# Memory rows' sums of squares behind the first high tiles, and two of four sets of turned memory rows copied by ScalarE

### What is the reference?

```python
def _rmsnorm(x, g):
    xf = x.astype(jnp.float32)
    y = xf * lax.rsqrt(jnp.mean(xf * xf, axis=-1, keepdims=True) + RMS_EPS)
    return (y * g.astype(jnp.float32)).astype(x.dtype)

def _mem_kv(mem, g, w_k, w_v):
    n, m, _ = mem.shape
    hm = _rmsnorm(mem, g)                      # mem: 1 x 256 x 2048
    return ((hm @ w_k).reshape(n, m, MEM_HEADS, MEM_HEAD_DIM),   # w: 2048 x 512
            (hm @ w_v).reshape(n, m, MEM_HEADS, MEM_HEAD_DIM))

mkv = [_mem_kv(mem_prompt, norm_mem_kv[l], mem_w_k[l], mem_w_v[l]) for l in range(DEPTH)]
```

### What does the change do?

The sums of squares of the two memory rows' tiles go from the head of ScalarE's program to behind its 16 first high tiles. VectorE's work on them (`diagonals(0)`) goes behind all its low tiles, and TensorE's statistics matmul from behind the first block of `memv0` to behind the fourth. ScalarE copies the second and the fourth set of turned rows: the second before its first weight split, the fourth behind the second high tile and the second half of the first weight block. VectorE waits for either copy where it made it before.

```diff
@@ scalar engine
-            eng.wait_ge(zeros_ready, 1)
-            for c in range(2):
-                rows_sum(("mem", c), c)
+            def memory_turned(g, c, j):
+                eng.wait_ge(turned, g + 1)
+                eng.wait_ge(acc_free, g)
+                src = acc[:, 2 * (g % 2):2 * (g % 2) + 2, :].rearrange("p b (s c) -> p (b s) c", c=P)
+                nc.scalar.copy(memT[:, 8 * j:8 * j + 8, c * P:(c + 1) * P], src).then_inc(acc_free, 1)
+
+            memory_turned(G0["memload0"] + 1, 0, 1)
             at[0] = 1
             hi_half(0, 0)
             eng.wait_ge(acc_free, G0["xload"] + 1)
...
                 high_x("memkv0", m, memT[:, m, :], TP)
                 if m == 1:
                     hi_half(0, 1)
+                    memory_turned(G0["memload2"], 1, 1)
                 if m % 4 == 3 and m < 12:
                     upto(1 + m // 4)
+            eng.wait_ge(zeros_ready, 1)
+            for c in range(2):
+                rows_sum(("mem", c), c)
             eng.dma_start(mask[:, :, :], a["c_mask"]).then_inc(mask_in, 16)
             eng.dma_start(invc, a["c_inv"]).then_inc(mask_in, 16)
             root(STAT["mem"], TP)
@@ tensor engine
-            def value_phase(name, tile, ready, after):
+            def value_phase(name, tile, ready, after, behind=0):
...
-                    if i == 0:
+                    if i == behind:
                         after()
...
-            value_phase("memv0", None, xs_wait("memkv0"), lambda: row_statistics(STAT["mem"], 1, False))
+            value_phase("memv0", None, xs_wait("memkv0"), lambda: row_statistics(STAT["mem"], 1, False),
+                        behind=3)
@@ vector engine
             memory_turned(G0["memload0"], 0, 0)
-            memory_turned(G0["memload0"] + 1, 0, 1)
+            eng.wait_ge(acc_free, G0["memload1"])
             memory_turned(G0["memload1"], 1, 0)
             eng.wait_ge(turned, TURN0["xload"] + 1)
             v.tensor_copy(gains[:, :], acc[:, 2 * (G0["xload"] % 2), 0:176]).then_inc(acc_free, 1)
-            memory_turned(G0["memload2"], 1, 1)
+            eng.wait_ge(acc_free, G0["memload2"] + 1)
...
                 low_x("memkv0", m, memT[:, m, :], TP)
-                if m == 1:
-                    diagonals(0).then_inc(diag_ready, 1)
                 if m % 4 == 3:
                     upto(m // 4)
+            diagonals(0).then_inc(diag_ready, 1)
             rms(STAT["mem"], TP, 2)
```

### What did one profiled run look like?

How to read it: one execution, slowest core, us unless ns; L and a number is a source line. 1 busy time by engine, 2 the same in 40 slices (tenths; PEclk the granted TensorE clock), 3 DMA queues, 4 the chain that set the end, 5 groups by cost and what they waited for, 6 DMA issues and landing times.

```text
span 2334.4 us, 46612 instructions
## 1 busy us (share of the span) xinstructions
PE 2313.4 (99%) x19196; PEld 2284.4 (98%) x19196; DVE 1333.2 (57%) x1683; ACT 963.9 (41%) x1153; POOL 105.4 (5%) x126
## 2 busy tenths in 40 slices
PE   9999999999999999999999999999999999999999
PEld 8999998999999999999999998999999999999999
DVE  6778556655545554455646765675554455544554
ACT  7434445433333333334444434553333333333343
POOL 0000112000000000000101022110000000000001
PEclk9999999999999999999999999999999999999999
DMA  8665765555555555555566567655555555555553
GB/s 280 195 194 172 236 206 177 177 179 180 180 180 180 180 179 179 180 178 180 172 194 210 158 195 235 216 164 180 180 180 179 180 179 177 179 178 181 178 171 126
DMA packets 383192, 433.31 MB, mean 186 GB/s; under 512 B 13888, under 2 KB 350096, under 8 KB 382558
## 3 DMA queue, kind: packets, MB, share of 16 engines
q1 hardware_dynamic: 373902, 401.72, 55.1%
q0 software_dynamic: 8464, 29.49, 3.7%
q10 hardware_dynamic: 720, 0.58, 0.1%
HBM read 426.21 MB, written 6.45 MB: 185 GB/s over the span
## 4 chain that ended last, share of the span: by engine, by line
PE 98%; DVE 1%; ACT 1%; DMA 0%; issue 0%; DVEq 0%; SPq 0%; ACTq 0%
PE acc L799 30%; PE acc L801 30%; PE acc L800 30%; PE acc L876 1%; PE acc L877 1%; PE acc L884 1%; PE ab L895 1%; PE ab L1055 0%; PE acc L1010 0%; DMA hA_flat<-in_mem_prompt 0%; PE acc L979 0%; PE acc L989 0%; PE ab L979 0%; PE ab L946 0%; PE ab L1114 0%; PE ab L1092 0%
## 5 line engine op out<-in xcount | busy, mean ns | idle before, releaser
L799 PE MATMUL acc<-xs,whi 128*128 128x264 f32 (+1 forms) x3776 | 1081.1, 286 | 0.3 <-DVE xs L1346 0.3
L801 PE MATMUL acc<-xs,wlo 128*128 128x264 f32 (+1 forms) x3776 | 1073.1, 284 | 0.0
L800 PE MATMUL acc<-xs,whi 128*128 128x264 f32 (+1 forms) x3776 | 1072.2, 284 | 0.0
L477 ACT ACTIVATE whi<-raw 128x1024 fp32r<-128x1024 f32 x744 | 762.5, 1054 | 716.6 <-DMA raw<-in_ffn_w_up 289.3
L1297 DVE TENSOR_TENSOR wlo<-raw,whi 128x1024 fp32r<-128x1024 f32 x744 | 878.2, 1231 | 208.8 <-ACT whi L477 186.6
L801 PEld LDWEIGHTS acc<-xs,wlo 128*128 128x128 f32 x3776 | 713.1, 189 | 0.0
L800 PEld LDWEIGHTS acc<-xs,whi 128*128 128x128 f32 x3776 | 710.7, 188 | 0.3
L799 PEld LDWEIGHTS acc<-xs,whi 128*128 128x128 f32 x3776 | 709.2, 188 | 0.8 <-issue 0.5
L799 PE MATMUL acc<-hA,whi 128*128 128x264 f32 (+1 forms) x1216 | 346.3, 285 | 1.6 <-DVE hA L1584 1.6
L801 PE MATMUL acc<-hA,wlo 128*128 128x264 f32 (+1 forms) x1216 | 345.7, 284 | 0.0
L800 PE MATMUL acc<-hA,whi 128*128 128x264 f32 (+1 forms) x1216 | 345.0, 284 | 0.0
(11 more groups left out here) (297 smaller groups left out, 1163.8 us busy)
## 6 DMA issues: line engine op xcount, KB each, us to landing
raw<-in_ffn_w_gate SPq DMA_DIRECT2D x176, 512.0 KB, 3.5
raw<-in_ffn_w_up SPq DMA_DIRECT2D x176, 512.0 KB, 3.5
raw<-in_ffn_w_down SPq DMA_DIRECT2D x176, 512.0 KB, 3.6
raw<-in_dil_w_q SPq DMA_DIRECT2D x48, 512.0 KB, 3.6
raw<-in_pool_w_in SPq DMA_DIRECT2D x32, 512.0 KB, 3.6
raw<-in_pool_w_out SPq DMA_DIRECT2D x32, 512.0 KB, 3.7
raw<-in_mem_w_v SPq DMA_DIRECT2D x16, 512.0 KB, 6.3
raw<-in_mem_w_k SPq DMA_DIRECT2D x16, 512.0 KB, 4.7
```

The costliest lines, as they stand in the source:

```text
L477: nc.scalar.activation(half_block(whi, n, half), half_block(raw, n, half), ACT.Copy).then_inc(hi_ready, 1)
L799: mm(out, w_hi, hi_, start=first, stop=False)
L800: mm(out, w_hi, lo_, start=False, stop=False)
L801: return mm(out, w_lo, hi_, start=False, stop=last)
```

### How fast was the old version?

| what | value |
|---|---|
| median of 3 runs | 2338.23 us (2336.01 to 2339.54) |
| profiled execution: its time, its span | 2336.17 us, 2334.4 us |
| busy: TensorE, VectorE, ScalarE | 99%, 57%, 41% |
| chain of work that ended last | TensorE 98%, VectorE 1%, ScalarE 1% |
| two sums of squares on ScalarE (line 626) | 6.10 to 10.68 us |
| gain columns copied by VectorE (line 1383) | 11.03 to 11.36 us |
| first low tile on VectorE (line 1391) | 13.76 us |
| first product of `memv0` | 14.39 us |
| statistics matmul of the memory rows (line 911) | 22.58 to 23.19 us |
| first product of `memk0` | 39.79 us |

### What did the forecast say?

TensorE was taken to bound the kernel and the 33 us the change acts on. Later first product 0.8, pause 11.2 and lower clock 2.5 summed to 14.5 us more, giving 2352.5 us, range 2347.5 to 2356.

### Faster or slower?

Run time stayed within half a per cent, up by 0.5%.

The changed kernel takes 2347.95 us (median of 6 runs, 2347.14 to 2350.23), against 2337.97 us (median of 6) for the kernel before in the same comparison: slower by 10.0 us; the ratio on record is 1.005 with a 95% interval of 1.004 to 1.006, rounded to three decimals. The range on record, 2347.5 to 2356 us, holds it with 0.45 us to spare at its lower end.

A forecast was written before the change was run, and what follows sets the result against it.

The forecast's parts named there:

- ScalarE gains nothing at the front by losing the sums: Front: the path does not run through the sums; first high tiles wait for gain columns, delivered at 11.36 us as before.
- The last turned set, copied by ScalarE, delays the first product by 0.8 us: Front: its 1.22 us copy stands on ScalarE behind high tiles and weight split; first product about 0.8 us later, paid in full.
- The pause before the memory keys is 11.2 us: End of memory values: TensorE waits about 11.2 us for table load, roots, sixteen tiles, split, VectorE's low half and hand-overs.
- The clock falls in the pause: Behind the pause: granted clock drops as after the 2 us front pause, there worth 2.8 us; taken as 2.5 us.
- Later stages give nothing back: After the pause: later stages are TensorE-bound, so none of the lost time is recovered.
- The sum is 14.5 us: Whole kernel: 0.8 later first product, 11.2 pause and 2.5 clock make 14.5 us slower.
- The way to the other side: Strongest counter-case: 4.4 us freed on ScalarE, first product up to 3 us earlier, next weights split before the roots; 2335 us.

### Why the direction and the cause were right, and the sum too large

The main cause of the measured loss is the place of the statistics matmul. Behind the fourth weight block of the memory values it lets ScalarE's root start only when that product is over, and behind the root, in program order, stand sixteen high tiles and then the split of the weights that TensorE needs next. TensorE stood still for 9.42 us there and then ran some 5 us at half clock. With that one matmul moved in the old kernel, and nothing else, the pause was again 9.42 us and the kernel took 2347.50 us against 2335.69 us. With the weights split ahead of the root, and the matmul left in its late place, there was no pause and it took 2337.54 us. The changed kernel was profiled twice; the second execution, whose second tile of memory rows was turned nearly when it was before (8.83 against 8.79 us), is the one compared below.

- *ScalarE gains nothing at the front by losing the sums.* Right. Before, they ended at 10.68 us, and the gain columns, for which the first high tile waits, were there at 11.36 us; the tile started at 11.53 us. With the sums moved away it started at 11.54 us, after 0.27 us of waiting for the same columns.
- *The last turned set, copied by ScalarE, delays the first product by 0.8 us, and that is paid in full at the end.* The delay was about right: 0.70 us (15.09 against 14.39 us), with the copy ending at 14.29 us in program order behind the high tiles and the weight split. But the first product came 0.53 us later (14.92 us) also in a kernel whose front was left as it was, so the scatter there is nearly as large. That it is paid in full is not what the runs show. With the weights split ahead of the root and the same front, the first product came at 15.22 us, and yet the first product of the memory keys came at 39.60 us, 0.19 us earlier than before. Only 7 products of the memory values took 0.63 us or more there, at half clock, against 12 before. In the second execution of the changed kernel it was 13, and TensorE was done with the memory values and the statistics 1.15 us later than before. Why the clock rises after fewer products in one execution than in another is not shown.
- *The pause before the memory keys is 11.2 us.* The chain was the right one, the size was not: 9.42 us. The step that failed is the table load of 1.28 us. The sum put it behind the statistics; it ran ahead of the wait, from 30.59 to 31.87 us in the first of the two executions, while ScalarE was idle anyway; the root came at 41.79 us. The rest of the difference, 0.5 us, is small overestimates of 0.1 to 0.2 us each in the roots, the tiles, the split and the hand-overs.
- *The clock falls in the pause, worth 2.5 us.* Right. The granted clock was 0.50 behind the pause, and the first 24 products of the memory keys took 5.2 us instead of 2.92 us, a loss of 2.3 us. The loss varies: behind the same pause in the old kernel with the late matmul alone they took 4.61 us, a loss of 1.7 us. With the matmul behind the third block the pause was 3.83 us, the clock fell as well, and the loss was 1.5 us. The example that the term was taken from, the 2 us pause at the front, is less clean: two waits of 0.54 and 0.85 us lie shortly ahead of it, so the trace does not show which idle time brought that fall. The Trainium skill, "TensorE: Matmul & The Clock Gate", section "HAM oscillation — how this bites in real kernels", prices time at half clock at half of its length; an estimate by that rule for some 5 us at half clock is 2.5 us, and the 2.3 us of the trace agree nearly.
- *Later stages give nothing back.* Right: the first 24 products of the memory keys ended 12.9 us later than before (55.58 against 42.71 us), and the span was 12.8 us longer.
- *The sum is 14.5 us.* With the terms as measured it is 0.7 + 9.4 + 2.3 = 12.4 us; with the 1.15 us by which TensorE was done later in place of the 0.7 it is 12.9 us, against a span 12.8 us longer. The two comparisons of medians gave 10.0 and 12.7 us; the changed kernel's medians were 2347.95 and 2348.38 us, those of the unchanged kernel 2337.97 and 2335.69 us. So most of the spread between the two answers is the kernel before's own. The interval of the first comparison reaches to a ratio of 1.006, rounded, which is about 12.9 us at least, and that of the second from 7.7 to 15.6 us; both take in 12.4.
- *The way to the other side: the freed time of ScalarE lets the first product start up to 3 us earlier, and the weights are split ahead of the root; then 2335 us.* Neither came about. The first weight split had waited for its DMA and ran at 10.21 us (10.58 before), the first high tile waited for the gains, and the first product came later, not earlier. With the weights put ahead of the root by a further edit the kernel took 2337.54 us, not below the kernel before: the front has nothing to give.

What stays open is the 1.85 us by which that last kernel's median lies over the one before. Its interval includes no difference. In its profile the later start at the front is made up for by the first product of the memory keys (39.60 against 39.79 us), so the copies on ScalarE are not seen in it. TensorE waits 0.63 us at 58.07 us, behind low tiles that the edit moved on VectorE, and about 2 us come from a stretch at 1380 to 1460 us, where the clock was 0.98 and not 1.00, and which no edit touches. What brings that fall of the clock is not shown.

### What carries over to other kernels?

Moving a step later on one engine also moves everything that stands behind its waiter in program order on another. Before such a move, read what the waiting engine has next in its program, and whether the bottleneck needs any of it: here one small matmul moved later cost 9.4 us of standstill, because weight splits stood behind the root that it feeds. Work on an engine that is idle anyway (the sums of squares before the gains arrive) costs nothing where it is, and taking it away from there brings nothing.

### What did the runs show of the hardware?

- A table load runs ahead of the wait of the operation that needs it, if the engine is idle: in the changed kernel it started at 30.59 us, its root at 41.79 us; with the statistics matmul alone moved it started at 24.72 us, its root at 39.64 us. It belongs in a sum only where the engine has been busy up to the wait: with the weights split ahead of the root it started at 38.74 us, right behind the last split, and the root at 40.04 us, right behind the load.
- A single pause of 3.83 us in a TensorE that had run at full clock was enough for the granted clock to fall to 0.50. What such a fall costs is not fixed: behind two pauses of 9.42 us the same 24 products lost 2.3 and 1.7 us.
- The clock also fell where no edit had been made: at 1420 to 1430 us it was 0.83 in two of the six profiled executions and 1.00 in the other four, with waits of TensorE there of at most 1.8 to 2.4 us in all of them.
- The mean granted clock of one and the same kernel differs from execution to execution: over the runs of the kernel before that were timed with the experiments it was 0.996 for the longest (2339.64 us) and 0.999 for the shortest (2334.47 us). The Trainium skill, "TensorE: Matmul & The Clock Gate", section "Part 1: The HAM clock gate (the "warmup" mystery)", says that the number of slow matmuls at a kernel's start varies from run to run. The traces agree, near the start: of the first products of the memory values 12 ran at half clock in the kernel before, 13 in one execution of the changed kernel, and 7 with the weights split ahead of the root. Where each of the runs that were only timed lost its share they do not show.
